# Conv group of an encoder layer: depthwise convolution as products with dense matrices of the taps over four phases of time, in a pipeline over blocks of 512 tokens

## What was changed

The projections are computed tokens-first: for each of four phases s a product takes the tokens s, s+4, s+8, ... of the block as its 128 rows and all 512 channels as its columns, gates to one bank and values to another. The gate is a tanh of half the gate, u is (1 + tanh) times the value, and the factor 1/2 is in the taps. For each of 16 groups of 32 channels, u is transposed to a tile whose 128 partitions are 4 phases by 32 channels and whose columns are the 128 steps of four tokens (and 8 of the block before). The convolution of one channel group is 9 products of 128 by 128 by 128 (with the taps spread out as 128x128 matrices, four diagonals in each block row) and one with a row of ones for the bias; the output has tokens on partitions. The mean and variance come from VectorE's bn_stats and bn_aggr, the root from GpSimd; two VectorE passes apply the LayerNorm, ScalarE the swish, and TensorE transposes the result back. Each block's LayerNorm is issued among the projections of the next block. The bodies of the removed functions are the ones printed above and are left out here.

```diff
             with ExitStack() as ph:
                 winc = sb(ph, "winc", [128, KC, 1024], BF16)
...
+                W = sb(ph, "W", [128, 16, 9, 4, 32], BF16)
+                cwv = sb(ph, "cwv", [128, 16, 9, 4], F32)
+                half = sb(ph, "half", [128, 32], F32)
+                lng = sb(ph, "lng", [128, 512], F32)
+                lnb = sb(ph, "lnb", [128, 512], F32)
+                onesb = sb(ph, "onesb", [128, 128], BF16)
+                brow = sb(ph, "brow", [128, 512], BF16)
+                xg = [sb(ph, f"c_xg{i}", [128, KC, NG], BF16) for i in range(2)]
                 sig = [sb(ph, f"sig{i}", [128, NG], F32) for i in range(2)]
...
+                utm = sb(ph, "utm", [128, 16, 4, 32], BF16)
+                uT = [sb(ph, f"uT{i}", [128, 16, 136], BF16) for i in range(2)]
+                uS = sb(ph, "uS", [128, 16, 16, 2], BF16)
+                t1 = [sb(ph, f"t1{i}", [128, 512], F32) for i in range(2)]
+                z = sb(ph, "z", [128, 4, 512], BF16)
+                bst = sb(ph, "bst", [128, 4, 2, 6], F32)
+                bmv = sb(ph, "bmv", [128, 4, 2], F32)
+                crs = sb(ph, "crs", [128, 4], F32)
+                uf = sb(ph, "uf", [128, 4, 512], F32)
+                hist, u64f = uf[0:64, 0, :], uf[0:64, 1, :]
+                hx = uf[0:64, 2:4, :].rearrange("p a b -> p (a b)").bitcast(BF16).rearrange("p (g s c) -> p g s c", g=16, s=4)
+                u64 = utm[0:64, :, :, :]
+                bt, bh = t1[0], z[:, 0, :]
+                cT = [ps(ph, f"c_T{i}", [128, 1024], BF16) for i in range(2)]
+                pG = ps(ph, "c_pG", [128, 512])
+                pV = ps(ph, "c_pV", [128, 512])
+                pc = ps(ph, "c_pc", [128, 2048])
             with ExitStack() as ph:
                 win = sb(ph, "win", [128, KC, 2048], BF16)
...
         CG = [("p", g * NG, NG) for g in range(4)] + [("s", NPR, 64)]
+        TORD = [("x", t, 0) for t in range(4)]
+        for g_ in range(4):
+            for step in (("x", 0), ("x", 1), ("z", 0), ("x", 2), ("z", 1), ("x", 3)):
+                if step[0] == "x" and 4 * g_ + 4 + step[1] < NT:
+                    TORD.append(("x", 4 * g_ + 4 + step[1], 0))
+                if step[0] == "z" and g_ >= 1:
+                    TORD.append(("z", g_ - 1, step[1]))
+            TORD += [("u", g_, 0), ("u", g_, 1)]
+        TORD += [("h", 4, 0), ("n", 4, 0), ("z", 3, 0), ("z", 3, 1), ("z", 4, 0), ("z", 4, 1)]
+        TAT = {use: n for n, use in enumerate(TORD)}
+        def tbank(*use):
+            return cT[TAT[use] % 2]
...
+            e.dma_start(out=cwv[:], in_=cwv_d).then_inc(l_cw, 16)
+            e.dma_start(out=half[:], in_=half_d).then_inc(l_cw, 16)
             gain("conv", n_mix)
+            e.dma_start(out=bt[:], in_=cb_d.partition_broadcast(128)).then_inc(l_cb, 16)
+            for tt, dd in ((lng, clg_d), (lnb, clb_d)):
+                e.dma_start(out=tt[:], in_=dd.partition_broadcast(128)).then_inc(l_cm, 16)
+            w.wait_ge(s_hz, 1)
             for i in range(2):
...
+                e.dma_start(out=hist[32 * i + 2:32 * i + 32, :], in_=st_conv[i]).then_inc(l_hist, 16)
             for g, (kind, c0, n) in enumerate(CG):
                 w.wait_ge(s_xTc, NB["conv"] + min(NT, 4 * g + 4))
...
+                e.dma_start(out=xn_dram[:, :, c0:c0 + n], in_=xg[g % 2][:, :, 0:n]).then_inc(t_xn[g % 2], 16)
+            w.wait_ge(s_cuh, 1)
+            e.dma_start(out=convp_out[0:2, :], in_=uf[120:121, 2:4, :]).then_inc(t_cvo, 16)
+            e.dma_start(out=convp_out[2:30, :].rearrange("(t s) c -> t s c", s=4), in_=uf[121:128, :, :]).then_inc(t_cvo, 16)
+            w.wait_ge(s_cuh, 2)
+            for i in range(2):
+                e.dma_start(out=convs_out[i], in_=u64f[32 * i + 2:32 * i + 32, :]).then_inc(t_cvo, 16)
             after_conv(w)
...
+            e.memset(hist, 0.0).then_inc(s_hz, 1)
+            e.memset(uT[0][:, :, 0:8], 0.0).then_inc(s_halo, 1)
+            rstds("conv", 0, 4)
+            def taps(q):
+                w.wait_ge(l_cw, 32)
+                c = slice(4 * q, 4 * q + 4)
+                e.tensor_tensor(out=W[:, c, :, :, :].rearrange("p g a s c -> p (g a s) c"),
+                                in0=cwv[:, c, :, :].rearrange("p g a s -> p (g a s)").unsqueeze(2).to_broadcast([128, 144, 32]),
+                                in1=half[:, :].unsqueeze(1).to_broadcast([128, 144, 32]), op=ALU.mult).then_inc(s_W1, 1)
+            taps(2)
+            rstds("conv", 4, 8)
+            e.memset(onesb[:], 1.0).then_inc(s_ones, 1)
+            e.memset(brow[:], 0.0).then_inc(s_brow, 1)
+            w.wait_ge(l_cb, 16)
+            w.wait_ge(s_brow, 1)
+            for r in range(3):
+                w.wait_ge(s_bt, 2 * r)
+                e.tensor_copy(out=brow[32 * r:32 * r + 1, :], in_=bt[32 * r:32 * r + 1, :]).then_inc(s_brow, 1)
+                w.wait_ge(s_brow, r + 2)
+                if r < 2:
+                    e.tensor_copy(out=bh[0:96, :], in_=bt[0:96, :]).then_inc(s_bt, 1)
+                    w.wait_ge(s_bt, 2 * r + 1)
+                    e.tensor_tensor(out=bt[0:96, :], in0=bt[0:96, :], in1=bh[0:96, :], op=ALU.subtract).then_inc(s_bt, 1)
+            taps(3)
+            w.wait_ge(l_hist, 32)
+            e.tensor_scalar(out=hx, in0=hist.rearrange("p (g c) -> p g c", g=16).unsqueeze(2).to_broadcast([64, 16, 4, 32]),
+                            scalar1=2.0, scalar2=None, op0=ALU.mult).then_inc(s_hx, 1)
+            def ln_roots(g):
+                rows = 128 if g < 4 else 16
+                w.wait_ge(s_bmv, 4 * g + 4)
+                w.wait_ge(s_n2, 4 * g)
+                e.tensor_scalar(out=crs[0:rows, :], in0=bmv[0:rows, :, 1], scalar1=EPS, scalar2=None, op0=ALU.add).then_inc(s_cre, 1)
+                w.wait_ge(s_cre, g + 1)
+                e.tensor_tensor(out=crs[0:rows, :], in0=crs[0:rows, :], in1=mhalf[0:rows, :].to_broadcast([rows, 4]),
+                                op=ALU.pow).then_inc(s_crs, 1)
+            for g in range(4):
+                if g >= 1:
+                    w.wait_ge(s_uTc, 2 * g)
+                    w.wait_ge(s_pc, 2 * g - 2)
+                    e.tensor_copy(out=uT[g % 2][:, :, 0:8], in_=uT[(g - 1) % 2][:, :, 128:136]).then_inc(s_halo, 1)
+                    ln_roots(g - 1)
+                rstds("conv", min(NT, 4 * g + 8), min(NT, 4 * g + 12))
+            w.wait_ge(s_cuf, 4)
+            e.tensor_scalar(out=uf[96:128, :, :], in0=uf[96:128, :, :], scalar1=0.5, scalar2=None, op0=ALU.mult).then_inc(s_cuh, 1)
+            w.wait_ge(s_cuh, 1)
+            ln_roots(3)
+            w.wait_ge(s_u64, 1)
+            e.tensor_scalar(out=u64f, in0=u64f, scalar1=0.5, scalar2=None, op0=ALU.mult).then_inc(s_cuh, 1)
...
+                def claim(*use):
+                    n = TAT[use]
+                    if n >= 2:
+                        kind, g, h = TORD[n - 2]
+                        if kind == "x":
+                            w.wait_ge(s_xTc, nb + g + 1)
+                        elif kind == "z":
+                            w.wait_ge(s_ymc, 2 * g + h + 1)
+                        else:
+                            w.wait_ge(s_uTc, {"u": 2 * g + h + 1, "h": 12, "n": 16}[kind])
+                    return tbank(*use)
+                def x_transposes(t):
+                    bank = claim("x", t, 0)
+                    w.wait_ge(s_idb, 1)
+                    w.wait_ge(s_xn, nb + t + 1)
+                    for k in range(KC):
+                        mm = e.transpose(out=bank[:, k * 128:(k + 1) * 128], in_=xnb[(nb + t) % 2][:, k * 128:(k + 1) * 128], identity=idb[:])
+                    mm.then_inc(s_xT, 1)
+                def project(g, s):
+                    n = 4 * g + s
+                    lhs = xg[g % 2][:, :, s:512:4] if g < 4 else xg[0][:, :, 0:64]
+                    rows = 128 if g < 4 else 64
                     w.wait_ge(l_winc, 16)
                     w.wait_ge(s_xTc, nb + min(NT, 4 * g + 4))
...
+                    w.wait_ge(s_ct, n)
+                    for k in range(KC):
+                        mm = e.matmul(pG[0:rows, :], lhsT=lhs[:, k, :], rhs=winc[:, k, 512:1024], start=(k == 0), stop=(k == KC - 1))
+                    mm.then_inc(s_cg, 1)
+                    w.wait_ge(s_cu, n)
+                    w.wait_ge(s_cuf, n - 12)
+                    for k in range(KC):
+                        mm = e.matmul(pV[0:rows, :], lhsT=lhs[:, k, :], rhs=winc[:, k, 0:512], start=(k == 0), stop=(k == KC - 1))
+                    mm.then_inc(s_cv, 1)
+                def u_transposes(g, hf):
+                    bank = claim("u", g, hf)
+                    w.wait_ge(s_cu, 4 * g + 4)
+                    for i in range(8):
+                        mm = e.transpose(out=bank[:, i * 128:(i + 1) * 128],
+                                         in_=utm[:, 8 * hf + i, :, :].rearrange("p s c -> p (s c)"), identity=idb[:])
+                    mm.then_inc(s_uT, 1)
+                def sample_transposes(kind, src):
```

(275 more changed lines are left out.)

221 lines of the change are left out of this document (18 added, 203 removed).

## The program it belongs to

```python
def conv_group(c_val, c_gate, buf, w_dw, b_dw, ln_g, ln_b):
    u = c_val * jax.nn.sigmoid(c_gate)
    u_ext = jnp.concatenate([buf.astype(u.dtype), u], axis=1)
    y = lax.conv_general_dilated(          # depthwise, causal, width 31
        u_ext, w_dw[:, None, :].astype(u.dtype), window_strides=(1,), padding='VALID',
        dimension_numbers=('NWC', 'WIO', 'NWC'), feature_group_count=D_CONV) + b_dw
    y = jax.nn.silu(layer_norm(y, ln_g, ln_b))     # over the 512 channels of a token
    return y, u_ext[:, -CONV_BUF:]                 # the last 30 rows are an output
...
z = rms_norm(x, w['mix_norm']) @ w['w_in']         # c_val, c_gate: columns 0 to 1023 of w_in
```

## The kernel as it stood

| | before |
|---|---|
| profiled execution | 2064.08 us |
| its span on the slowest core | 2062.5 us (cores: 2036.2 to 2062.5) |
| TensorE busy over the span | 1718.7 us (83%), VectorE 812.4, ScalarE 605.5, GpSimd 221.0 |
| 527 to 557 us (start of the conv stage) | TensorE busy 10.90 of 30 us, clock 0.53 |
| 568 to 597 us (taps of the first group) | TensorE busy 28.55 of 29 us, clock 1.00 |
| 597 to 637 us (its LayerNorm, next projections) | TensorE busy 24.98 of 40 us, clock 0.82 |
| 637 to 676 us | TensorE busy 34.87 of 39 us, clock 0.80 |
| scaling a 128-token tile (VectorE) | 1280 ns, 17 times |
| squares of a tile (ScalarE) | 1057 ns, 17 times |
| copy of a transposed tile (ScalarE) | 1012 ns, 17 times |
| writing the diagonals (VectorE) | 4284 ns, 4 times |
| float32 column sums (TensorE) | 819 and 646 ns, 32 times each |

### Profiler output for the unedited kernel

How to read it: one execution, slowest core, us unless ns; L and a number is a source line. 1 busy time by engine, 2 the same in 40 slices (tenths; PEclk the granted TensorE clock), 3 DMA queues, 4 the chain that set the end, 5 groups by cost and what they waited for, 6 DMA issues and landing times.

```text
span 2062.5 us, 26357 instructions; the slowest of 8 cores (2036.2 to 2062.5 us)
## 1 busy us (share of the span) xinstructions
PE 1718.7 (83%) x9160; PEld 809.7 (39%) x9160; DVE 812.4 (39%) x1213; ACT 605.5 (29%) x1189; POOL 221.0 (11%) x316
## 2 busy tenths in 40 slices
PE   5999999999488788358998735778668999999997
PEld 2444443444233233323444322334324444444443
DVE  2544345344521211235665401244324534354446
ACT  4411111111522322345554252543335211111123
POOL 2200000000600000102222140000012100000003
PEclk9999999999798778679999857988878999999998
DMA  9440234100400000190000194000026121033003
GB/s 218 84 62 3 30 45 58 21 1 1 75 21 0 21 21 3 30 147 21 1 22 4 51 165 96 1 0 1 1 32 102 29 44 22 10 62 62 1 38 131
DMA packets 68081, 89.62 MB, mean 43 GB/s; under 512 B 5339, under 2 KB 49115, under 8 KB 67953
## 3 DMA queue, kind: packets, MB, share of 16 engines
q0 software_dynamic: 46960, 53.67, 18.1%
q1 hardware_dynamic: 20993, 34.27, 5.3%
HBM read 125.55 MB, written 16.04 MB: 69 GB/s over the span
## 4 chain that ended last, share of the span: by engine, by line
PE 71%; ACT 7%; DMA 7%; DVE 6%; issue 5%; POOL 2%; DVEq 0%; ACTq 0%; POOLq 0%; SPq 0%
PE ps_pd_f L620 15%; PE ps_pg_f L588 15%; PE ps_pu_f L600 15%; PE ps_c_pc L679 6%; PE ps_a_pA L980 3%; PE ps_a_pA L903 3%; DMA sb_ktm<-ck_in 2%; PE ps_hb L737 2%; PE ps_hb L727 2%; DMA sb_wu_f<-w1u 2%; PE ps_c_pp L665 1%; DMA sb_win<-w_in 1%; PE ps_hb L804 1%; PE ps_c_pp L687 1%; PE ps_c_pc L665 1%
## 5 line engine op out<-in xcount | busy, mean ns | idle before, releaser
L588 PE MATMUL ps_pg_f<-sb_xnT_f,sb_wg_f 128*128 128x512 bf16 (+1 forms) x1760 | 354.0, 344 | 7.0 <-ACT sb_xnT_f L1011 5.5
L600 PE MATMUL ps_pu_f<-sb_xnT_f,sb_wu_f 128*128 128x512 bf16 (+1 forms) x1760 | 352.9, 344 | 2.2 <-DVE sb_hT_f L1349 1.4
L620 PE MATMUL ps_pd_f<-sb_wd_f,sb_hT_f 128*128 128x512 bf16 (+1 forms) x1496 | 341.3, 380 | 2.4 <-DVE sb_xres L1378 2.0
L1041 ACT ACTIVATE sb_sg_f<-ps_pg_f 128x512 f32<-128x512 f32 (+1 forms) x220 | 114.8, 522 | 748.9 <-PE ps_pg_f L588 742.8
L1349 DVE TENSOR_TENSOR sb_hT_f<-sb_sg_f,ps_pu_f 128x512 bf16<-128x512 f32 (+1 forms) x220 | 130.5, 594 | 469.9 <-PE ps_pu_f L600 462.8
L1378 DVE SCALAR_TENSOR_TENSOR sb_xres<-ps_pd_f,sb_xres 128x512 f32<-128x512 f32 (+1 forms) x408 | 275.7, 689 | 66.7 <-DVE sb_xres L1378 34.2
L588 PEld LDWEIGHTS ps_pg_f<-sb_xnT_f,sb_wg_f 128*128 128x128 bf16 x1760 | 151.0, 98 | 177.0 <-issue 16.8
L600 PEld LDWEIGHTS ps_pu_f<-sb_xnT_f,sb_wu_f 128*128 128x128 bf16 x1760 | 151.4, 98 | 170.6 <-issue 7.2
L620 PEld LDWEIGHTS ps_pd_f<-sb_wd_f,sb_hT_f 128*128 128x128 bf16 (+1 forms) x1496 | 143.1, 99 | 187.4 <-issue 29.4
L679 PE MATMUL ps_c_pc<-sb_ubf,sb_dg 128*128 128x512 bf16 (+1 forms) x620 | 128.0, 371 | 9.5 <-DVE sb_ubf L1416 5.4
L1325 DVE SCALAR_TENSOR_TENSOR sb_scr<-sb_xres,sb_rstd,sb_gb 128x1024 bf16<-128x1024 f32 x68 | 86.4, 1282 | 113.1 <-PE ps_c_pT L563 40.5
(11 more groups left out here) (208 smaller groups left out, 1541.8 us busy)
## 6 DMA issues: line engine op xcount, KB each, us to landing
y_out<-sb_yb_f SPq DMA_DIRECT2D x16, 512.0 KB, 2.7
sb_xres<-x_in SPq DMA_DIRECT2D x3, 2048.0 KB, 19.7
sb_wd_f<-w1d POOLq DMA_DIRECT2D x5, 1024.0 KB, 11.4
sb_wd_f<-w2d POOLq DMA_DIRECT2D x5, 1024.0 KB, 8.5
sb_wg_f<-w1g POOLq DMA_DIRECT2D x4, 1024.0 KB, 12.6
sb_wu_f<-w1u POOLq DMA_DIRECT2D x4, 1024.0 KB, 17.6
xn_dram<-sb_c_xg SPq DMA_DIRECT2D x4, 1024.0 KB, 5.1
sb_hxg<-xn_dram SPq DMA_DIRECT2D x4, 1024.0 KB, 8.5
```

Source lines behind the costliest of these rows:

```text
L588: mm = e.matmul(pg[b][:, 0:n], lhsT=wgs[s][:, k, fi * 128:(fi + 1) * 128], rhs=xnT[:, k, c0:c0 + n], start=(k == 0), stop=(k == KC - 1))
L600: mm = e.matmul(pu[b][:, 0:n], lhsT=wus[s][:, k, fi * 128:(fi + 1) * 128], rhs=xnT[:, k, c0:c0 + n], start=(k == 0), stop=(k == KC - 1))
L620: mm = e.matmul(pd[d % 3][0:rows, :], lhsT=hT[i % 2][:, fi, lc:lc + rows], rhs=wds[s][:, fi, dh * 512:(dh + 1) * 512], start=(fi == 0), st ...
L1041: e.activation(out=sg[b][:, 0:n], in_=pg[b][:, 0:n], func=AF.Silu).then_inc(s_sg, 1)
```

## A guess before measuring

TensorE was taken to set the pace at 34 us a group, 160 us less over four groups; against it about 8 us at the start and 15 at the end, net 137 off 2064, about 1930 us, range 1890 to 1990.

## Measured

Faster: a run takes 6.8% less time than it did.

The median of 5 runs is 1925.37 us (1921.75 to 2171.73); before it was 2099.23 us. The ratio to the kernel before is 0.9322, 95% interval 0.9281 to 0.9364: about 140 us less. The ratio compares fast runs alone: it leaves out, on both sides, the executions that took longer, as some do with either kernel, with the granted clock of a die's cores low, so that the 140 us are less than the difference of these two medians. The profiled execution took 1923.0 us with a span of 1921.4 us (cores: 1908.2 to 1921.4). The forecast was 1930 us.

The account below looks back on a forecast made before the run.

Parts of the forecast that it names:

- The price of a product: Convolution and transposes on TensorE: 0.056 us for one product of 128 columns, so 160 products take 9.0 us a group.
- The LayerNorm's round: Between groups of the conv stage: a group's LayerNorm now runs beside the next group's projections; no separate size given.
- 7 us a group for hand-overs: Each of the four groups: 7 us added to TensorE's work for hand-overs and some low clock.
- saving of 40 us a group: Four groups of the conv stage: 73.8 us a group becomes 34 us, 4 x 40 = 160 us less.
- TensorE's 34 us a group: Each of the four groups: 26.5 us of TensorE work plus 7 us for hand-overs and some low clock.
- 26.5 us of work: TensorE in a group: taps 9.0 us, 64 projections 13.9 us, transposes 3.6 us together; float32 column sums go.
- the 17 forecast: VectorE some 17 us of work in a group, ScalarE about as much; neither should set the pace.
- The start: Start of the conv stage: about 8 us more, for more constants and taps spread out on GpSimd.
- The end: End of the conv stage: about 15 us more, as the last LayerNorm and the sample group follow each other bare.
- The way to the slower side: Groups with low clock, 56 us plus 22 us of LayerNorm hand-overs: 78 us each, about 2110 us; chance of slower 0.03.

## Afterwards

### Why the forecast held, and where its terms were off

The kernel went from 2064 us (the profiled execution) to 1925 us, a ratio of 0.932 (0.928 to 0.936), where 1930 us was forecast. The main cause, about half of the gain, is the time that TensorE spends on the taps, which it had on the path all the time (what the groups lose with products left out, 73.5 us, is the time of these products, 72.9). With 21 of the 31 taps taken out of the old kernel, so that its taps took 8.7 us a group instead of 26.9, it gained 77 us (62 to 93) of the 140 us, 73.5 of them in the four groups. With the new convolution issued three times over, the new kernel lost 91 us: 70 in the four groups, where the taps then took the old time again, and most of the rest in the sample group, where they took far longer than the old ones. In the four groups 143 us went, so from either end the taps are about half; most of the other half is the LayerNorm's round.

**The price of a product.** The forecast took 0.056 us for a product of 128 columns from eight transposes in 0.45 us. The nine products of a channel group took 0.50 us, 0.056 us each, though every one has a new weight tile. TensorE's time went by the columns that stream through, and a diagonal weight tile spends 128 rows on one tap of a channel: 124 x 512 = 63,488 columns for the taps of a group became 160 x 128 = 20,480. The Trainium skill, in TensorE: Matmul & The Clock Gate, section Back-to-back issue gap, gives about 81 ns as the sustained spacing of a product of 128 columns with its weight load, and about 131 ns at 512 columns; about 56 and 216 ns are there the gaps of an isolated product. This trace has 56 and 217 ns in sustained chains, and the measurement decides. By the skill's sustained figures, an estimate, 16.2 us of taps (124 x 131 ns) would have become 13.0 us (160 x 81 ns), and not a third.

**The LayerNorm's round.** The forecast counted on a LayerNorm that runs beside the next projections and on 7 us a group for hand-overs. Put bare behind each block, the new LayerNorm cost 40 us more (1965 us), with 11 us from the last product of a block to the next projection and a lower clock for the first products behind it (2.72 us for eight, not 1.73). So the pipeline is worth 40 us. The other saving lies in the round itself, which was 30 us between the last tap and the next projection and is 11 us when it is bare: its float32 column sums on TensorE alone took 8.5 us a group, and with three quarters of them left out the old kernel gained 29 us (18 to 41) over runs some of which had a lower clock on some cores, and 20 us in the four groups against a core at the full clock. Each old round also had three loads of a function table on ScalarE on its path, 1.28 us each, since its functions changed between the sigmoid, the logarithm and the swish; with tanh and swish alone, the trace of the new kernel shows no such load in the stage.

**Do the parts add up?** In the four groups 143 us went, on a core of the old kernel whose clock was full in the taps (276.6 us to 133.6). The taps are 73.5 of them, the pipeline 37 and three quarters of the sums 20; some 12 are left for the last quarter of the sums and the rest of the shorter round. The function table's twelve loads on the chain of the old groups, 15.4 us, could fill that alone, but no run takes them out by themselves. The parts were measured on two different kernels, so their sum is a tally and not a proof. The sample group and the end give 13.8 us back. On a core where the clock stood at 0.81 for two groups the old groups took 295.2 us, and the forecast started from that core; its saving of 40 us a group therefore had some 4.6 us in it that go with that clock, and whether the change is what keeps the clock up there no run shows. The 1930 us came out all the same, because the 2064 us are the time of that same core. What the change is credited with is less sure: five runs of the old kernel in which no core's mean clock was under 0.915 took 2049 to 2056 us, 124 to 130 us more than the new kernel's median.

**TensorE's 34 us a group.** Forecast were 26.5 us of work and 7 of hand-overs, 34 in all; the groups took 38.7, 31.3, 32.8 and 30.7 us, 33.4 on average. The sum held better than its terms: TensorE was busy 29.1 us a group and idle 4.3 us (8.1 in the first, 2.8 to 3.1 in the others). Some of the 2.6 us more of work are the first products behind a wait, where the granted clock was 0.50, the lower of the two levels, and nine products took 0.96 us instead of 0.50. VectorE and ScalarE were busy 16.6 and 16.1 us a group, near the 17 forecast, and yet the largest wait of the later groups was for ScalarE: the copies that spread the result back over time take 2.46 us each, against 1.02 us for a copy of the same size without that stride, and TensorE idled 1.3 to 1.9 us a group behind them:

```profile
604.64 0.46 PE ps_c_T L728 x8
605.18 0.41 ACT sb_c_xg L1131
...
610.44 2.46 ACT sb_ymc L1231
...
613.13 0.78 PE ps_c_T L752 x8
...
615.47 0.96 PE ps_c_pc L781 x9
```

**The start, forecast at 8 us more, was mis-sized.** From the last residual of the FFN to the first projection it was 30.3 us instead of 29.6, 0.7 us more. The taps that GpSimd spreads out did cost time, but in the first group: a scaling of a tile on VectorE that runs at the same time took 7.2 us instead of 1.28, TensorE idled 7.61 us, and without GpSimd's two operations the second group started 7.1 us earlier. That is why the first group took 38.7 us and the others 31 to 33; 8 us in all, but in another place than the forecast put them. That the 34 us a group held is luck in part: without GpSimd's two operations the four groups took 125.8 us, 31.4 each, and the cost that the forecast had put at the start filled the difference.

**The end, forecast at 15 us more,** was 36.3 us instead of 22.4, 13.9 us more: the last block's LayerNorm and the sample group's follow each other bare.

**The way to the slower side,** a group of 78 us with the clock low and the LayerNorm's hand-overs on top, did not come about: the granted clock over the four groups was 0.90, and no stretch of idle TensorE in them was longer than 7.6 us. (At the lower clock the forecast put a group at 56 us; by the row it names, 1.03 us against 0.45, the 26.5 us would be 61.)

### What to carry to other kernels

Count the columns that TensorE streams, and ask what share of the weight tile's rows does work: a depthwise convolution by diagonals wastes nearly all of it, and putting four time phases by 32 channels on the partitions cut the columns by three, and the time of the taps with them. Then look for the round that all engines go through between two blocks; shorten it first (here from 30 to 11 us, with tokens on the partitions, the statistics on VectorE and no change of function table; only the old column sums were measured by themselves), and put what is left among the next block's products (40 us). A set-up operation on an engine that looks idle is to be placed where VectorE has no pass over two SBUF inputs on the path: here GpSimd's cost 7 us.

### What the runs showed of the hardware

- While GpSimd spread out the taps from two SBUF inputs (7.95 us), a VectorE scaling with two SBUF inputs that takes 1.28 us otherwise took 8.83 and 7.20 us, and ended about 1.1 us behind GpSimd's; with GpSimd's operation taken away it was 1.28 and 1.29 us. The Trainium skill, in SBUF — State Buffer, section Who interferes with whom, has as a rule that a VectorE instruction with two SBUF inputs contends with a GpSimd instruction that reads SBUF; it calls the port pair that they share an exclusive lock, and says that the order of issue decides who blocks. These rows agree with it: GpSimd's operation had started first both times (543.57 against 543.77 us, 570.92 against 572.75).
- A ScalarE copy of 128x1024 bfloat16 from PSUM took 1.02 us, and 2.46 us where its output goes to every fourth element.
- The clock of TensorE can stand between its two levels (1.2 and 2.4 GHz, 0.5 and 1.0 of the record): through two groups of the old kernel it was granted 0.81 with TensorE busy without a gap (31 products of 512 columns in 8.15 us, 0.263 us each), on cores 0 and 1; cores 6 and 7 had it in the third and fourth group. On core 3 the clock was 1.00 in the same products. What brings it about stays open.
